# A two-layer decoder trunk on one Trainium2 core: probabilities times V with V stationary, probabilities divided on GpSimd

**Profiler page.** The page is one execution under the profiler, slowest core; times in us unless marked ns, Lnnn a source line. Parts: engine busy times, 40 slices in busy tenths (PEclk is TensorE's granted clock), DMA queues, the critical chain, the costliest instruction groups (busy, mean ns, idle before and its releaser), DMA issues.

```text
span 1385.0 us, 18463 instructions
## 1 busy us (share of the span) xinstructions
PE 1363.1 (98%) x7396; PEld 1034.6 (75%) x7396; DVE 899.6 (65%) x1087; ACT 672.2 (49%) x773; POOL 54.3 (4%) x125
## 2 busy tenths in 40 slices
PE   9999999999999999999999999999999999999995
PEld 6788879878789888557777677777677777777762
DVE  6899979978778765116566575657574665668513
ACT  2773563533468444026365554555463645546311
POOL 6000000000000000100000000000000000000020
PEclk9999999999999999999999999999999999999998
DMA  9948849989554579999999999999999999999995
GB/s 367 418 178 329 327 143 394 397 325 360 187 209 152 226 284 414 368 396 420 421 421 410 422 422 421 419 406 422 421 420 407 420 397 411 423 421 421 420 421 218
DMA packets 72862, 500.56 MB, mean 361 GB/s; under 512 B 8512, under 2 KB 8640, under 8 KB 15298
## 3 DMA queue, kind: packets, MB, share of 16 engines
q1 hardware_dynamic: 69986, 490.91, 87.7%
q0 software_dynamic: 2784, 8.41, 1.6%
HBM read 496.12 MB, written 4.21 MB: 361 GB/s over the span
## 4 chain that ended last, share of the span: by engine, by line
PE 95%; DVE 2%; DMA 2%; ACT 1%; issue 0%; POOL 0%; DVEq 0%; ACTq 0%; POOLq 0%
PE ps L2089 21%; PE ps L2091 21%; PE ps L2090 21%; PE ps L2609 20%; PE ps L2151 2%; PE ps L2589 2%; PE ps L2650 2%; DMA raw<-in_moe_w_dram 2%; PE ps L2315 1%; PE ps L2298 1%; DVE lo L1372 0%; ACT hi L844 0%; PE ps L2305 0%; PE ps L2452 0%; PE ps L2159 0%
## 5 line engine op out<-in xcount | busy, mean ns | idle before, releaser
L1400 DVE TENSOR_TENSOR lo<-raw,hi 128x2048 fp32r<-128x2048 f32 x138 | 311.4, 2287 | 86.6 <-ACT hi L861 86.5
L2089 PE MATMUL ps<-hi,hT_hi 128*128 128x512 f32 (+3 forms) x912 | 355.2, 390 | 3.0 <-DVE hT_lo L1426 1.9
L2091 PE MATMUL ps<-hi,hT_lo 128*128 128x512 f32 (+3 forms) x912 | 349.0, 383 | 0.0
L2090 PE MATMUL ps<-lo,hT_hi 128*128 128x512 f32 (+2 forms) x844 | 322.2, 382 | 0.0
L861 ACT ACTIVATE hi<-raw 128x2048 fp32r<-128x2048 f32 x138 | 257.3, 1915 | 3.7 <-DMA raw<-in_moe_w_dram 3.7
L2089 PEld LDWEIGHTS ps<-hi,hT_hi 128*128 128x128 f32 x912 | 171.3, 188 | 45.7 <-issue 12.5
L2091 PEld LDWEIGHTS ps<-hi,hT_lo 128*128 128x128 f32 x912 | 171.2, 188 | 32.7
L1372 DVE TENSOR_TENSOR lo<-raw,hi 128x2048 fp32r<-128x2048 f32 (+3 forms) x82 | 174.5, 2143 | 26.8 <-ACT hi L844 25.5
L2090 PEld LDWEIGHTS ps<-lo,hT_hi 128*128 128x128 f32 x844 | 158.7, 188 | 27.5
L2089 PE MATMUL ps<-hi,bT_hi 128*128 128x512 f32 (+2 forms) x416 | 163.9, 394 | 0.0
L2609 PE MATMUL ps<-raw,bT_first 128*64 128x256 f32 (+1 forms) x1048 | 159.3, 453 | 4.3 <-DMA raw<-in_moe_w_dram 4.3
(11 more groups left out here) (369 smaller groups left out, 1263.4 us busy)
## 6 DMA issues: line engine op xcount, KB each, us to landing
raw<-in_moe_w_dram SPq DMA_DIRECT2D x275, 1024.0 KB, 9.3
r<-in_moe_w_dram SPq DMA_DIRECT2D x52, 1024.0 KB, 9.5
raw<-in_w_ada_dram SPq DMA_DIRECT2D x40, 1024.0 KB, 7.0
raw<-in_w_fd_dram SPq DMA_DIRECT2D x11, 1024.0 KB, 7.4
raw<-in_w_ga_dram SPq DMA_DIRECT2D x8, 1024.0 KB, 5.8
raw<-in_w_gb_dram SPq DMA_DIRECT2D x8, 1024.0 KB, 5.8
raw<-in_w_ab_dram SPq DMA_DIRECT2D x8, 1024.0 KB, 6.0
raw<-in_w_fg_dram SPq DMA_DIRECT2D x8, 1024.0 KB, 7.5
```

Source lines behind the costliest of these rows:

```text
L1400: dve.tensor_tensor(low_of(r), raw_of(r), high_of(s).bitcast(f32), ALU.subtract).then_inc(raw_done, 1)
L2089: pe.matmul(o, wh, mh, start=first, stop=False)
L2090: pe.matmul(o, wh, ml, start=False, stop=False)
L2091: return pe.matmul(o, wl, mh, start=False, stop=last)
```

**Old kernel.**

- time, median of 3 runs: 1386.73 us (1386.1 to 1387.78)
- profiled execution: 1386.74 us, span 1385.0 us
- TensorE busy / share of the chain of waits: 98% / 95%
- VectorE, ScalarE, GpSimd busy: 65%, 49%, 4%
- TensorE busy, 76 to 110 us and 440 to 470 us: the whole time, clock 1.00
- VectorE busy, 104 to 110 us: 5.96 of 6.00 us
- DMA, 600 to 1340 us: 1.00 to 1.01 busy, 410 to 421 GB/s
- TensorE busy, 600 to 1340 us: the whole time

**Computes.**

```python
def attend(i):                      # i: block of 128 queries
    s = jnp.einsum('bqhd,bkhd->bhqk', qb, k).astype(jnp.float32) * scale
    s = jnp.where(kpos[None, :] <= qpos[:, None], s, -jnp.inf)
    p = jax.nn.softmax(s, axis=-1).astype(v.dtype)
    return jnp.einsum('bhqk,bkhd->bqhd', p, v)

# hybrid_mixer
y_a = gmlp_spatial_gating(u, v, gln_g, gln_b, g_ws, g_bs) @ w_branch_a
y_b = mla_attention(c_q, c_kv, k_rope, cos, sin, q_norm, w_uq, kv_norm, w_ukv) @ w_branch_b
merged = jax.nn.sigmoid(gate_a) * y_a + jax.nn.sigmoid(gate_b) * y_b
return merged @ w_out
```

**Modification.** V becomes the stationary operand and the turned probabilities the moving one. The product is then already turned: head `h` lands on partitions 0 to 63 or 64 to 127 of the bank, two heads side by side, and no second turn is needed. The division can no longer be done per partition on that product, so the probabilities are divided before `turn_p`: VectorE takes the inverse of each unit's sums, and GpSimd multiplies the unit by it.

```diff
@@ -288,7 +288,7 @@
 QT_BANK, KT_BANK = (1, 2, 3, 4), (5, 6, 0, 1)
 S_BANK = {0: 2, 2: 3, 3: 4, 1: 5, 4: 0, 5: 1}
 PT_BANK = {0: 2, 2: 3, 3: 4, 1: 5, 4: 4, 5: 5}
-BR_BANK = (0, 1, 6, 4)
+BR_BANK = (0, 1, 2, 4)
 GATE_BANK = {("a", 0): (6, 7), ("b", 0): (3, 7), ("a", 1): (6, 4), ("b", 1): (3, 7)}
 MERGED_BANK = ((4, 6), (0, 7))
 AB_BANK = ((5, 0), (1, 2))
@@ -344,7 +344,7 @@
         small = sb("small", [P, 4])
         warm = sb("warm", [P, 1])
         mx, nmx = sb("mx", [P, 6, 4]), sb("neg_max", [P, 6, 4])
-        psum_p, rinv = sb("sum_p", [P, 6, 4]), sb("rinv", [P, T, HEADS])
+        psum_p, rinv = sb("sum_p", [P, 6, 4]), sb("rinv", [P, 6, 4])
         rope_t = sb("rope_t", [P, 2, T * HALF])
         lt_mask = sb("lt_mask", [P, EXPERTS, EXPERTS])
         spare_no = sb("spare_no", [P, SPARE, EXPERTS])
@@ -382,7 +382,6 @@
         qT = r6[0:QKD, 0:HEADS * SEQ].rearrange("p (h s) -> p h s", h=HEADS)
         kT = r6[0:QKD, HEADS * SEQ:2 * HEADS * SEQ].rearrange("p (h s) -> p h s", h=HEADS)
         ln_g, ln_b = r6[:, HEADS * SEQ:HEADS * SEQ + GW], r6[:, HEADS * SEQ + GW:HEADS * SEQ + 2 * GW]
-        o_tok = r6[:, 0:T * GW].rearrange("p (t d) -> p t d", t=T)
         merged = r6[:, HEADS * SEQ:2 * HEADS * SEQ].rearrange("p (t d) -> p t d", t=T)
         y_exp = r6[:, 0:T * D].rearrange("p (t d) -> p t d", t=T)
         xn = r6[:, T * D:2 * T * D].rearrange("p (t d) -> p t d", t=T)
@@ -531,7 +530,8 @@
         qT_full, kT_full, qT_copied, kT_copied = (sem(n) for n in ("qT_full", "kT_full", "qT_copied", "kT_copied"))
         vn_ready, z_full, uz_ready = sem("vn_ready"), sem("z_full"), sem("uz_ready")
         sc_full, s_ready, nmx_ready, p_ready = (sem(n) for n in ("sc_full", "s_ready", "nmx_ready", "p_ready"))
-        pT_full, pT_copied, o_full, o_ready = (sem(n) for n in ("pT_full", "pT_copied", "o_full", "o_ready"))
+        pT_full, pT_copied, o_full, p_divided = (sem(n) for n in ("pT_full", "pT_copied", "o_full", "p_divided"))
+        rinv_ready = sem("rinv_ready")
         brT_full, brTh_ready, brT_ready = sem("brT_full"), sem("brTh_ready"), sem("brT_ready")
         sig_done, mg_done, mth_ready, mt_ready = (sem(n) for n in ("sig_done", "mg_done", "mth_ready", "mt_ready"))
         gate_half, branch_half, mt_full = sem("gate_half"), sem("branch_half"), sem("mt_full")
@@ -573,7 +573,7 @@
                 elif slot == NRAW:
                     sp.wait_ge(x_done, T * (L + 1))
                 elif slot == NRAW + 1:
-                    sp.wait_ge(brT_full, 4 * L)
+                    sp.wait_ge(o_full, T * L)
                 elif slot == NRAW + 2:
                     sp.wait_ge(mt_full, 4 * L)
                 elif slot == HIDDEN_AT:
@@ -750,10 +750,19 @@
                     link(m)
             m.then_inc(ang_ready, 1)
 
+            def divide_p(l):
+
+                for u in UNIT_ORDER:
+                    heads, keys = (4, P) if u < 2 else (2, SEQ)
+                    pool.wait_ge(rinv_ready, 6 * l + UNIT_AT[u] + 1)
+                    p = S[:, u % 4, :].rearrange("p (h s) -> p h s", h=heads)
+                    pool.tensor_tensor(p, p, rinv[:, u, 0:heads].unsqueeze(2).to_broadcast([P, heads, keys]), ALU.mult).then_inc(p_divided, 1)
+
             pool.wait_ge(used, CHUNK["m0.ck3"] + 1)
             load_ln(0)
             load_ws(0)
             mask_ws(0)
+            divide_p(0)
             spread_gate(0, gate_m, gate_m_in)
             pool.wait_ge(z_full, T)
             spread_gate(1, gate_f, gate_f_in)
@@ -763,6 +772,7 @@
             load_ws(1)
             load_ln(1)
             mask_ws(1)
+            divide_p(1)
             pool.wait_ge(z_full, 2 * T)
             spread_gate(3, gate_f, gate_f_in)
             pool.wait_ge(mt_full, 4 * L)
@@ -1036,7 +1046,10 @@
 
                 def branch_hi(i):
                     t = i % T
-                    act.wait_ge(brT_full, 4 * l + i + 1)
+                    if i < T:
+                        act.wait_ge(brT_full, T * l + i + 1)
+                    else:
+                        act.wait_ge(o_full, T * l + t + 1)
                     act.activation(bTh[:, 4 * (i // T):4 * (i // T) + 4, t * P:(t + 1) * P],
                                    ps[:, BR_BANK[i], :].rearrange("p (c s) -> p c s", c=4),
                                    ACT.Copy).then_inc(brTh_ready, 1)
@@ -1606,16 +1619,10 @@
                     link(dve.reduce_max(mx[:, u, 0:heads], sv, AX))
                     dve.tensor_scalar(nmx[:, u, 0:heads], mx[:, u, 0:heads], -(QKD ** -0.5), None, ALU.mult).then_inc(nmx_ready, 1)
 
-                def scale_o(t):
-                    dve.wait_ge(p_ready, 6 * l + (4, 6)[t])
-                    if t == 0:
-                        src, dst = psum_p[:, 0:2, 0:4], rinv[:, 0, :].rearrange("p (a b) -> p a b", a=2)
-                    else:
-                        src, dst = psum_p[:, 2:6, 0:2], rinv[:, 1, :].rearrange("p (a b) -> p a b", a=4)
-                    link(dve.reciprocal(dst, src))
-                    dve.wait_ge(o_full, T * l + t + 1)
-                    dve.tensor_tensor(o_tok[:, t, :].rearrange("p (h d) -> p h d", h=HEADS), ps[:, 2, :].rearrange("p (h d) -> p h d", h=HEADS),
-                                      rinv[:, t, :].unsqueeze(2).to_broadcast([P, HEADS, VD]), ALU.mult).then_inc(o_ready, 1)
+                def inverse_sums(u):
+                    heads = 4 if u < 2 else 2
+                    dve.wait_ge(p_ready, 6 * l + UNIT_AT[u] + 1)
+                    dve.reciprocal(rinv[:, u, 0:heads], psum_p[:, u, 0:heads]).then_inc(rinv_ready, 1)
 
                 def branch_lo(i):
                     t = i % T
@@ -1645,14 +1652,18 @@
 
                 for u in (0, 2, 3, 1):
                     soft(u)
+                for u in (0, 2, 3):
+                    inverse_sums(u)
+                upto(f"m{l}.ga1", 0)
+                inverse_sums(1)
                 upto(f"m{l}.gb0", 0)
                 soft(4)
                 soft(5)
-                scale_o(0)
                 upto(f"m{l}.ab0", 0)
+                inverse_sums(4)
+                inverse_sums(5)
                 for i in range(3):
                     branch_lo(i)
-                scale_o(1)
                 upto(f"m{l}.gb1", 0)
                 branch_lo(3)
                 for j in range(4):
@@ -2300,28 +2311,25 @@
                     m.then_inc(sc_full, 1)
 
                 def turn_p(u):
-                    pe.wait_ge(p_ready, 6 * l + UNIT_AT[u] + 1)
+                    pe.wait_ge(p_divided, 6 * l + UNIT_AT[u] + 1)
                     for c in range(4):
                         m = pe.transpose(ps[:, PT_BANK[u], c * P:(c + 1) * P], S[:, u % 4, c * P:(c + 1) * P], ident[:, :])
                     m.then_inc(pT_full, 1)
 
                 def weigh_v(t):
                     pe.wait_ge(pT_copied, 6 * l + (4, 6)[t])
-                    if t:
-                        pe.wait_ge(o_ready, T * l + 1)
-                    for h in range(HEADS):
+                    for j in range(HEADS // 2):
                         for kb in range(t + 1):
-                            slot, c = (h // 4, h % 4) if t == 0 else ((2 + h // 2) % 4, (h % 2) * 2 + kb)
-                            m = pe.matmul(ps[:, 2, h * VD:(h + 1) * VD], pT[:, slot, c * P:(c + 1) * P],
-                                          v_tok[:, kb, h * VD:(h + 1) * VD], start=(kb == 0), stop=(kb == t))
+                            for h in (2 * j, 2 * j + 1):
+                                slot, c = (h // 4, h % 4) if t == 0 else ((2 + h // 2) % 4, (h % 2) * 2 + kb)
+                                m = pe.matmul(ps[(h % 2) * VD:(h % 2 + 1) * VD, BR_BANK[T + t], j * P:(j + 1) * P],
+                                              v_tok[:, kb, h * VD:(h + 1) * VD], pT[:, slot, c * P:(c + 1) * P],
+                                              start=(kb == 0), stop=(kb == t))
                     m.then_inc(o_full, 1)
 
-                def turn_branch(i):
-                    t, src = i % T, (u_g, o_tok)[i // T]
-                    if i >= T:
-                        pe.wait_ge(o_ready, T * l + t + 1)
+                def turn_branch(t):
                     for c in range(4):
-                        m = pe.transpose(ps[:, BR_BANK[i], c * P:(c + 1) * P], src[:, t, c * P:(c + 1) * P], ident[:, :])
+                        m = pe.transpose(ps[:, BR_BANK[t], c * P:(c + 1) * P], u_g[:, t, c * P:(c + 1) * P], ident[:, :])
                     m.then_inc(brT_full, 1)
 
                 def gate(name, t):
@@ -2380,11 +2388,8 @@
                 turn_p(5)
                 turn_branch(0)
                 turn_branch(1)
-                pe.wait_ge(sig_done, 8 * l + 1)
-                turn_branch(2)
                 weigh_v(1)
                 gate("gb0", 0)
-                turn_branch(3)
                 pe.wait_ge(sig_done, 8 * l + 2)
                 gate("gb0", 1)
                 pe.wait_ge(brT_ready, 4 * l + 4)
```

**Effect.** Slower: a run takes 0.93% more time than it did.

The changed kernel takes 1399.44 us (median of 4 runs, 1398.32 to 1400.29) against 1386.84 us before (four runs too): 1.0093 times as long, 95% interval 1.0081 to 1.0105. It is 12.6 us slower, and outside the predicted range. The profiled span grew from 1385.0 to 1398.5 us.

A forecast was written before the change was run, and what follows sets the result against it. TensorE was taken to bound both mixers; about 3.7 us lost in layer 0 and 0.5 us gained to 0.9 us lost in layer 1 summed to 3 us slower, 1389.6 us, range 1385.8 to 1394.5.

The forecast's parts named there:

- the time of a unit on GpSimd: Division ahead of the turn: about 2 ns a column, so about 1.2 us for 512 columns; four units end near 89.8 us.
- the wait for units 4 and 5: Inverse sums behind VectorE's low part: layer 0's turn 5.2 us late in place of 2.2; layer 1's wait about 1 us.
- the 2.2 us of the first turns: Each layer: the turn of probabilities that ended at 88.3 us ends near 90.5, 2.2 us lost to GpSimd's division.
- V stationary with two heads side by side: V products on TensorE: 48 at 0.06 us each in place of 0.115, 2.7 us saved per layer.
- no second turn of the result: Attention result on TensorE: 8 transposes dropped, 1.0 us gained per layer.
- the mixer's delay reaches the end undiminished: Ahead of the expert part: whatever TensorE gains or loses there moves the end.
- 3.7 us lost in layer 0: Layer 0 in all: about 3.7 us lost, including about 1.3 us from VectorE delivering the branch's low parts later.
- in layer 1 between 0.5 us gained and 0.9 us lost: Layer 1 in all: 0.5 us gained, or 0.9 us lost if the narrow products overlap only half.
- The rival on the faster side: GpSimd 0.7 us per unit, full overlap: layer 1 gains 3 us, layer 0 loses 1, 1384.7 us; no chance of its own.

**Why the prediction was wrong.**

The forecast was 1389.6 us with a range up to 1394.5 us; 1399.4 us was measured. The direction was right, the loss was four times as large.

**Main cause.** The division now stands between the exponentials and the turn of the probabilities, so that TensorE, which never idled there, waits for it: 10.7 us in nine waits. In the profiled execution, which grew by 13.5 us, TensorE's idle time in front of the branch products grew by 11.0 us and its busy time by 2.4 us, the lower clock's cost less the new product's saving. On GpSimd the division is stretched, since GpSimd's multiplication, which reads SBUF, and VectorE's low parts and adaLN sums, which read two operands from SBUF, exclude each other, one whole instruction at a time. With the division on GpSimd alone and the old product, the kernel took 1406.3 us, 19.6 us over the one before. Of these, 7.0 to 7.6 us went when the same multiplications were put on VectorE (1391.8 us with the new product); about 12 us stayed with the division at the same places. Against this stand the 6.9 us saved by the new product. In the changed kernel the first four units took 10.1 us in layer 0 and 8.2 us in layer 1; with VectorE held off meanwhile, four took 4.0 us, 1.03 to 1.04 us each, and the last turn of probabilities began 5.9 us earlier (89.3 in place of 95.2 us). With only an eighth of the columns multiplied, one still took up to 2.37 us beside VectorE and about 0.3 us without it.

**The step that failed: the time of a unit on GpSimd.** The prediction took a unit of 512 columns as 1.2 us, by extrapolating from GpSimd rows of 64 and 32 columns. As the time of GpSimd by itself that was fair, even a little long (1.03 us). But those rows stood beside an idle VectorE (busy for 0.00 us from 564.6 to 566.2 us), while the new instructions start just when VectorE begins a low part of 2.29 us. Four units were to end near 89.8 us and ended at 95.15 us. The profile before had the evidence: VectorE was busy for 5.93 of the 6 us from 84 to 90 us. The Trainium skill, SBUF — State Buffer, section "SBUF: two separate sides", says the port pair that VectorE and GpSimd share is "an exclusive lock, not a bandwidth split", held for the whole instruction, also between a VectorE instruction with two SBUF inputs and a GpSimd instruction that reads SBUF. This case's trace agrees: each GpSimd row that stood beside VectorE's two-operand instructions ends 0.9 us after the end of VectorE's row (0.15 us when it has 64 columns), and VectorE's sum issued at 87.26 us took 1.97 us in place of 1.22.

**A second step that failed: the wait for units 4 and 5.** Beside the 2.2 us of the first turns, the prediction counted 3.0 us more in layer 0 (5.2 in place of 2.2) and 1.0 us in layer 1 for TensorE's wait for these units, with VectorE's low part ahead of their inverse sums ending at 100.0 us as before. The low part stands behind the maxima of these units, and so behind their scores, which TensorE computes after the turns that waited: VectorE idled 3.8 us for the scores, and the low part ended at 105.99 us. But TensorE was as late itself, so that it waited only 0.25 and 0.34 us for them in layer 0 and not at all in layer 1. The loss lay in front of the first four turns: 5.9 and 4.2 us of waiting.

**The term that was missing: TensorE's clock.** The sum counted waiting time alone. While it waited for GpSimd, TensorE was busy for 1.40 of 4 us, and the granted clock went from 1.00 to 0.50; of the work behind the wait, the score products of units 4 and 5 took 3.62 us in place of 1.89. With products of constants filling the waits and all else unchanged the kernel took 1395.3 us: the clock at these waits makes 3.5 to 4.1 us of the 12.6. (It is a part of the costs above, not one beside them.)

**What held.** V stationary with two heads side by side, and no second turn of the result, was forecast to save 7.4 us in all; with the division on GpSimd but the old product and its second turn, the kernel took 6.9 us more than the changed one. The V products of the second block, 32 rows of the profile, took 1.97 us in place of 3.68. The agreement of the sums is in part luck: the forecast was 3.7 us for each layer at full clock, and the traces show 4.9 and 2.5 us, of which layer 0 owes a part to the halved clock (16 rows of V products took 3.51 us there, against 1.90 at full clock). That the division of units 4 and 5 would have to wait in layer 0 for VectorE's low part held too, though not its cost: the inverse sums came at 105.9 us, right behind the low part that had begun at 103.70 us. That the mixer's delay reaches the end undiminished was right as well: 8.6 us lost in layer 0 and 4.9 us in layer 1 make the 13.5 us by which the span grew. Forecast had been 3.7 us lost in layer 0, and in layer 1 between 0.5 us gained and 0.9 us lost.

**The rival on the faster side**, that GpSimd needs only 0.7 us per unit and the kernel gains 2 us, failed by the same step.

**What stays open.** With the division on VectorE the kernel is still 5.1 to 5.6 us over the one before, though the product saves 6.9 us. Its trace has TensorE waiting for the division in both layers (6.9 us in three waits) and the clock below 1.00 after it, but how these 12 us divide between the wait, VectorE's longer list and the clock wasn't separated. That the stretch up to the branch products lost 5.5 us in layer 0 and only 1.1 us in layer 1, where no adaLN sums of VectorE stand among the attention's steps, points to VectorE's list; it doesn't show it. Nor is there a run in which GpSimd multiplied undisturbed and VectorE's work was not late: with VectorE held off the time fell by only 2.6 us (one run), because its own work came late and TensorE waited 6.70 us at once for unit 4. How much of the 19.6 us the exclusion alone makes was therefore not measured by itself.

**What to carry to other kernels.**

A GpSimd instruction that reads SBUF is priced by what VectorE runs beside it, not by its length alone: here a unit of 1.03 us cost 2.0 to 3.1 us, and stretched VectorE's rows too. Before work is put on an idle engine, look whether it then stands in the chain, and what its neighbour does in just that stretch; an engine at 4% of the span is no promise. And look at a wait of TensorE twice: once as the gap, once for the work behind it, which may run at the lower clock. Not every wait costs it: with 64 columns multiplied, TensorE waited 0.70 and 1.64 us in layer 1 and the clock stayed at 1.00.

**What was not expected of the hardware.**

- GpSimd's and VectorE's instructions alternate whole: a multiplication of 64 columns took 2.37 us beside a low part of 2048 columns, and ended 0.15 us after it, against 0.55 us for two by themselves.
- Short bursts of work did not keep TensorE's clock, though in layer 0 no idle gap ahead of its fall was longer than 1.43 us: it fell to 0.50 in a stretch in which four transposes, 0.66 us together, came every 2 us (1.40 of 4 us busy), and with the gaps filled it stayed at 1.00.
- This one was assumed in the forecast and bore out: the rows of products with a 64-column stationary operand and 128 moving columns of f32 came every 0.06 us (32 rows in 1.97 us), against 0.115 us for the old ones with a 128-column stationary operand and 64 moving columns.
